# Moving the large SBUF buffers of a diffusion layer kernel to multiples of 1024 bytes

## The chip, the cores and the metric

The kernel runs on one core of one Trainium2 chip. The metric is the device time of one launch in microseconds, as the median of several runs.

## The reference

Two layers work on 256 latent tokens and 256 context tokens of width 1024. All of it is float32.

```python
for i in range(DEPTH):                                   # DEPTH = 2
    sh1, sc1, ga1, sh2, sc2, ga2 = ada_chunks(c, w_ada[i], b_ada[i])      # also for c_ctx
    h_l = modulate(rmsnorm(x, g_norm1[i]), sh1, sc1)     # h_c likewise, from ctx
    out_l, out_c = token_mixer(h_l, h_c, w_in[i], ...)   # attention, Fourier mixing, gates, w_out
    x = x + ga1 * out_l
    # context tokens pass through the experts in layer 0 only
    h2 = modulate(rmsnorm(x, g_norm2[i]), sh2, sc2)
    y = moe(h2, w_router, b_router, w_e_gate[i], w_e_up[i], w_e_down[i])  # 16 experts, top 2
    x = x + ga2 * y
return rmsnorm(x, g_final)
```

## The kernel before

Weights stream from HBM in pieces of 512 KB (two 128-row blocks of 512 columns). In the mixers and in layer 0's experts a piece lands in one of eight slots of `w_raw`, ScalarE rounds it into `w_hi`, VectorE subtracts to get `w_lo`, and TensorE does three float32r products with the two halves. Layer 1's experts skip the split: their 192 pieces land in a ring of 30 slots and TensorE reads them there as float32. The ring takes six slots of `ring_g` (at rG), then the sixteen of `ring16` (the bytes of `w_raw`, `w_hi` and `w_lo`), then the eight of `ring_h` (at rH), and a load waits until TensorE is done with the piece 30 before it. All SBUF addresses are given by hand: `place` hands out consecutive bytes, and most names are views into the few regions that it gave. The first free byte is 16481, so `base` is 16512, which is 128 past a multiple of 1024.

Of the kernel before, what the change touches and what calls it, by code (L numbers as in the profile page):

```python
# [7 lines left out]
F32 = mybir.dt.float32  # L8
# [7 lines left out]
P = 128  # L16
# [52 lines left out]
C_COLS = 2335  # L69
# [61 lines left out]
def build(nc, x, c, ctx_tok, c_ctx, w_ada, b_ada, g_norm1, w_in, lam_qk, g_subln, w_attn_out,  # L131
# [3 lines left out]

    base = -(-nc.sbuf_base // 64) * 64
    at = [base]

    def place(nbytes):  # L140
        o = at[0]
        at[0] += -(-nbytes // 32) * 32
        assert at[0] <= nc.sbuf_usable_end, (at[0], nc.sbuf_usable_end)
        return o

    def view(name, shape, dt, offset):
        return nc.alloc_sbuf_tensor_at(name, shape, dt, offset=offset)
# [3 lines left out]
    raw = view("w_raw", [P, RAW, CK, CW], F32, o_raw)  # L151
    whi4 = view("w_hi", [P, SPL, CK, CW], F32R, o_hi)
    wlo4 = view("w_lo", [P, SPL, CK, CW], F32R, o_lo)
    cst = view("cst", [P, C_COLS], F32, place(C_COLS * 4))
    rX, rH, rQ, rV, rG = place(16 * KB), place(32 * KB), place(32 * KB), place(16 * KB), place(32 * KB)
    X = view("x_feat", [P, KT, T], F32, rX)

# [84 lines left out]
    xT32 = view("xT32", [P, KT, P], F32, rG)  # L242

    def small(name, shape, dt=F32):
        return view(name, shape, dt, place(int(np.prod(shape[1:])) * 4))

    vrow = view("vrow", [P, P], F32, rV)
    vrow1 = view("vrow1", [P, P], F32, rV + KB)
    vec = [small(f"vec{i}", [P, V_ROWS]) for i in range(DEPTH)]
    mod = [small(f"mod{i}", [P, 48, 2]) for i in range(DEPTH)]  # L250
    sc1 = [small(f"sc1_{i}", [P, KT, 2]) for i in range(DEPTH)]
    sc2 = [small(f"sc2_{i}", [P, KT, 2]) for i in range(DEPTH)]
    csig = small("csig", [P, 16])
# [2090 lines left out]
```

## Time and profile before

| | |
|---|---|
| time, median of 3 runs | 1503.83 us (1499.17 to 1505.3) |
| span of the profiled execution | 1497.4 us |
| TensorE busy | 1388.3 us (93%) |
| VectorE busy | 797.8 us (53%) |
| ScalarE busy | 668.0 us (45%) |
| moved by DMA | 361.92 MB, mean 242 GB/s |
| chain that ended last | TensorE 83%, DMA 7%, VectorE 4%, ScalarE 4% |

The runs' times are of whole launches; the span is that of the one execution that the profiler took. The chain of waits is followed back from the last instruction, and its shares say which engine or transfer the end hung on.

### The profile page before, as it was taken

Reading aid. Unit: us, or ns where it says so; the run is one execution under the profiler, and the core shown is the slowest. Engines: PE = TensorE matmul, PEld = TensorE weight load, DVE = VectorE, ACT = ScalarE, POOL = GpSimd, SP = SyncE. Lnnn points to the kernel's source line nnn. Section 1 sums busy time; section 2 is a strip of 40 time slices with the busy share of each in tenths; the row PEclk is TensorE's granted clock in tenths of the full one; section 3 lists DMA queues with packets and bytes.
Section 4 is the critical chain, followed back from the end, with each engine's and each line's share of the span. In section 5 each row is a group of like instructions: output and inputs, shape, how many; then the busy total and the mean of one; then the engine's idle time right before and its main releaser. Section 6 shows DMA issues by size and latency. Waiting matters only on the chain.

```text
span 1497.4 us, 21622 instructions
## 1 busy us (share of the span) xinstructions
PE 1388.3 (93%) x8144; PEld 1054.0 (70%) x8144; DVE 797.8 (53%) x1319; ACT 668.0 (45%) x1105; POOL 170.0 (11%) x195
## 2 busy tenths in 40 slices
PE   4899999999998995899999996999998897999996
PEld 2777778885556874788888875998895696655652
DVE  2412354325774627899999976477338665111113
ACT  3632122234664316588888865563337643000001
POOL 5301110002320000041111111000000000000001
PEclk8899999999998996899999998999999998999997
DMA  9974564335872233699999985364331168999996
GB/s 372 339 274 141 194 237 158 86 98 196 255 225 85 87 110 139 205 399 382 402 381 371 370 320 181 99 189 147 99 125 59 68 226 318 415 415 415 415 415 253
DMA packets 117064, 361.92 MB, mean 242 GB/s; under 512 B 13938, under 2 KB 14259, under 8 KB 116338
## 3 DMA queue, kind: packets, MB, share of 16 engines
q1 hardware_dynamic: 91232, 272.81, 49.5%
q0 software_dynamic: 24992, 85.77, 15.9%
q10 hardware_dynamic: 754, 2.15, 0.4%
q8 instruction: 58, 0.95, 0.3%
q14 instruction: 28, 0.23, 0.0%
HBM read 341.38 MB, written 29.36 MB: 248 GB/s over the span
## 4 chain that ended last, share of the span: by engine, by line
PE 83%; DMA 7%; DVE 4%; ACT 4%; issue 1%; ACTq 0%; POOL 0%; SPq 0%; DVEq 0%; POOLq 0%
PE ps L602 19%; PE ps L604 18%; PE ps L603 18%; PE ps L1253 7%; PE ps L1275 3%; PE ps L880 3%; DMA w_raw<-in_w_ada 3%; PE ps L1056 2%; PE ps L1236 2%; PE ps L1033 2%; DMA ring<-in_w_e_down 1%; DMA ring_h<-in_w_e_down 1%; PE ps L1193 1%; PE ps L1044 1%; DMA w_raw<-in_w_in 1%
## 5 line engine op out<-in xcount | busy, mean ns | idle before, releaser
L598 DVE TENSOR_TENSOR w_lo<-w_raw,w_hi 128x1024 fp32r<-128x1024 f32 x224 | 270.4, 1222 | 318.9 <-ACT w_hi L594 317.4
L594 ACT ACTIVATE w_hi<-w_raw 128x1024 fp32r<-128x1024 f32 x224 | 235.7, 1058 | 332.4 <-PE ps L604 314.6
L602 PE MATMUL ps<-h_hi,w_hi 128*128 128x512 f32 (+1 forms) x704 | 249.4, 354 | 12.5 <-DVE h_lo L1772 6.9
L603 PE MATMUL ps<-h_lo,w_hi 128*128 128x512 f32 (+1 forms) x704 | 247.4, 351 | 0.0
L604 PE MATMUL ps<-h_hi,w_lo 128*128 128x512 f32 (+1 forms) x704 | 247.3, 351 | 0.0
L602 PEld LDWEIGHTS ps<-h_hi,w_hi 128*128 128x128 f32 x704 | 134.2, 191 | 35.0 <-DVE h_lo L1772 7.3
L604 PEld LDWEIGHTS ps<-h_hi,w_lo 128*128 128x128 f32 x704 | 134.1, 190 | 18.9
L603 PEld LDWEIGHTS ps<-h_lo,w_hi 128*128 128x128 f32 x704 | 134.2, 191 | 18.6
L598 DVE TENSOR_TENSOR w_lo_more<-w_raw,w_hi_more 128x1024 fp32r<-128x1024 f32 x96 | 114.3, 1220 | 3.6
L594 ACT ACTIVATE w_hi_more<-w_raw 128x1024 fp32r<-128x1024 f32 x96 | 100.9, 1060 | 21.9 <-PE ps L604 18.4
L565 POOL DMA_DIRECT2D w_raw<-in_w_ada x84 | 60.3, 727 | 337.5 <-PE ps L880 332.6
L1517 ACT ACTIVATE att_e<-ps,aneg 128x512 f32<-128x512 f32 (+1 forms) x96 | 58.3, 612 | 48.1 <-DVE aneg L1880 47.4
L1253 PE MATMUL ps<-ring,xT 128*64 128x256 f32 x560 | 65.2, 381 | 0.9 <-DMA ring<-in_w_e_up 0.9
L602 PE MATMUL ps<-w_hi,xg_hi 128*128 128x512 f32 x128 | 53.3, 416 | 4.8 <-DVE xg_lo L2166 4.8
L1253 PEld LDWEIGHTS ps<-ring,xT 128*64 128x64 f32 x560 | 40.2, 137 | 24.5 <-issue 6.1
L1879 DVE TENSOR_REDUCE amax<-ps 128x2 f32<-128x1024 f32 (+1 forms) x48 | 50.2, 1045 | 12.2 <-PE ps L1033 12.1
L1679 ACT ACTIVATE sg<-ps 128x256 f32<-128x256 f32 x16 | 6.1, 384 | 112.9 <-PE ps L1253 112.9
L1056 PEld LDWEIGHTS ps<-v_tok,att_at 128*128 128x128 f32 x320 | 39.3, 191 | 19.6 <-issue 12.9
L1033 PE MATMUL ps<-qk 64*128 64x512 f32 (+1 forms) x192 | 47.1, 569 | 6.1 <-ACT att_e L1517 4.7
L604 PE MATMUL ps<-w_hi,xg_lo 128*128 128x512 f32 x128 | 52.1, 407 | 0.0
L1056 PE MATMUL ps<-v_tok,att_at 128*128 128x128 f32 x320 | 48.3, 290 | 4.0 <-ACT att_at L1526 3.0
L603 PE MATMUL ps<-w_lo,xg_hi 128*128 128x512 f32 x128 | 52.0, 406 | 0.0
(325 smaller groups left out, 2552.2 us busy)
## 6 DMA issues: line engine op xcount, KB each, us to landing
w_raw<-in_w_ada POOLq DMA_DIRECT2D x84, 512.0 KB, 5.4
w_raw<-in_w_e_gate SPq DMA_DIRECT2D x64, 512.0 KB, 5.4
w_raw<-in_w_e_up SPq DMA_DIRECT2D x64, 512.0 KB, 7.5
w_raw<-in_w_e_down SPq DMA_DIRECT2D x64, 512.0 KB, 6.6
w_raw<-in_w_in SPq DMA_DIRECT2D x56, 512.0 KB, 3.8
ring<-in_w_e_up SPq DMA_DIRECT2D x40, 512.0 KB, 15.0
w_raw<-in_w_gate SPq DMA_DIRECT2D x32, 512.0 KB, 4.8
ring<-in_w_e_down SPq DMA_DIRECT2D x32, 512.0 KB, 15.3
```

What stands on the lines that cost most here:

```text
L565: sp.dma_start(ada_slot(m), w_chunk(w_ada[layer], CK * ch, CW * g)).then_inc(ada_in[m if m < AF else m % AB], 16)
L594: act.activation(whi(n), raw[:, slot(n), :, :], ACT.Copy).then_inc(hi_ready, 1)
L598: dve.tensor_tensor(wlo(n), raw[:, slot(n), :, :], whi(n).bitcast(F32), ALU.subtract).then_inc(lo_ready, 1)
L602: pe.matmul(acc, sh, mh, start=first, stop=False, skip_group_check=True)
L603: pe.matmul(acc, sh, ml, start=False, stop=False, skip_group_check=True)
L604: return pe.matmul(acc, sl, mh, start=False, stop=last, skip_group_check=True)
L880: m = pe.matmul(ps[r0:r0 + AROWS, 7, 0:AC], at_g, ada_slot(m_)[:, k, half * AC:(half + 1) * AC], start=first, stop=last, skip_group_check= ...
L1033: m = pe.matmul(ps[:, 2 * (j % 2) + m_, 0:keys(q)], QK[d, h, q * P:(q + 1) * P], QK[d, HEADS + h, 0:keys(q)], start=True, stop=True)
L1056: m = pe.matmul(ps[:, 6, 0:P], AT[:, t % 2, k * P:(k + 1) * P], V[:, k, h * P:(h + 1) * P], start=k == 0, stop=k == nk - 1, skip_group_che ...
L1253: m = pe.matmul(ps[HC * half:HC * (half + 1), 0 if kind == "g" else 1, 0:DE // 2], xT1[:, (e // 2) % 2, kt, HC * (e % 2):HC * (e % 2 + 1)] ...
L1517: act.activation(E[:, b, m_, 0:keys(q)], ps[:, 2 * b + m_, 0:keys(q)], ACT.Exp, bias=aneg[:, b, m_:m_ + 1], scale=ATT_SCALE, accum_out=asu ...
L1879: link(dve.tensor_reduce(amax[:, b, :], ps[:, 2 * b:2 * b + 2, 0:keys(q)], AX.X, ALU.max))
```

## The change

The constants (`cst`, 9340 bytes a partition) move from behind `w_lo` to the start. The regions begin at the next multiple of 1024 that leaves at least 512 bytes in front of it, and small tables go into that gap as long as they fit, otherwise behind the regions as before. All region sizes are multiples of 1024 bytes. Before, `w_raw`, `w_hi` and `w_lo` began 128 bytes past a multiple of 1024, and the regions rX, rH, rQ, rV and rG, behind the 9344 bytes of constants, 256 bytes past one. After, all eight begin at a multiple, and `w_raw` lies at 26624.

```diff
     base = -(-nc.sbuf_base // 64) * 64
-    at = [base]
+    o_cst = base
+    o_front = base + -(-C_COLS * 4 // 32) * 32
+    at = [-(-(o_front + 512) // 1024) * 1024]
+    front = [o_front, at[0]]
...
-    cst = view("cst", [P, C_COLS], F32, place(C_COLS * 4))
+    cst = view("cst", [P, C_COLS], F32, o_cst)
     rX, rH, rQ, rV, rG = place(16 * KB), place(32 * KB), place(32 * KB), place(16 * KB), place(32 * KB)
...
     def small(name, shape, dt=F32):
-        return view(name, shape, dt, place(int(np.prod(shape[1:])) * 4))
+
+        nbytes = -(-int(np.prod(shape[1:])) * 4 // 32) * 32
+        if front[0] + nbytes <= front[1]:
+            front[0] += nbytes
+            return view(name, shape, dt, front[0] - nbytes)
+        return view(name, shape, dt, place(nbytes))
```

## Rows read from the trace of the kernel before

**Rows 1.** Groups of instructions, 640 to 900 us: shapes xcount | busy us, mean ns | idle before
```profile
L598 DVE TENSOR_TENSOR w_lo<-w_raw,w_hi 128x1024 fp32r<-128x1024 f32 x84 | 100.6, 1220 | 7.3 <-ACT w_hi L594 6.1
L598 DVE TENSOR_TENSOR w_lo_more<-w_raw,w_hi_more 128x1024 fp32r<-128x1024 f32 x84 | 100.3, 1220 | 3.6
```

**Rows 2.** The chain of waits near its end: start us, length us, what
```profile
1445.80 15.56 DMA ring_h<-in_w_e_down
1461.85 19.95 DMA ring<-in_w_e_down
```

**Rows 3.** Layer 1's experts by stretch: PE, PEld, DVE, ACT, POOL busy, clock, DMA, GB/s
```profile
1360.00:1381.00 21.00, 21.00 (x157) 11.96 (x156) 2.92 (x5) 2.07 (x4) 1.95 (x2) 1.00 1.03 414
1381.00:1398.00 17.00, 17.00 (x134) 10.92 (x132) 2.66 (x5) 1.85 (x4) 0.97 (x1) 1.00 1.03 418
1398.00:1418.00 20.00, 20.00 (x154) 12.23 (x152) 2.65 (x5) 1.58 (x3) 0.97 (x1) 1.00 1.03 412
1418.00:1436.00 18.00, 18.00 (x141) 9.79 (x139) 2.66 (x5) 0.77 (x2) 1.95 (x2) 1.00 1.03 418
```

## The prediction

> The change moves addresses and nothing else: the same instructions, bytes, transfers and semaphores run in the same order. It can act in two places, then: in how long an engine takes over its operands, and in how fast transfers are written.
>
> Engines. The kernel before already works at two offsets. w_raw, w_hi and w_lo begin 128 bytes past a multiple of 1024, while w_hi_more and w_lo_more begin 256 bytes past one. The VectorE subtraction takes 1220 ns in both places [rows 1]. I expect nothing from the engines, and most of the span is TensorE work.
>
> Transfers. In layer 1's experts the stream of weights never pauses, and the chain of waits ends in its last two landings, 15.56 and 19.95 us [rows 2]; here the rate of the stream sets the end. Its ring of 30 slots passes through 16 slots at the 128-byte offset, then 14 at the 256-byte offset. By my count back from the last landing, the first kind fills the stretches at 1360 and 1398 us, the second those at 1381 and 1418 us. The rates are 414 and 412 GB/s against 418 and 418 [rows 3]: about 1.2% less at the odd offset. Of the 192 loads 102 go to those slots, 53.5 MB, which is 129.5 us at 413 GB/s and 127.9 at 418: 1.6 us less. In layer 0 the ada and mixer weights gain the same share of the few tens of microseconds in which TensorE waits for them, under 0.5 us. Layer 0's experts are bound by TensorE and give nothing. The sum is 2 us less, 1501.8 us, which is smaller than the spread of the three runs before.
>
> The strongest way to the other side: slightly earlier landings and other collisions in the memory shift the pauses of TensorE, its granted clock falls to half once more for some 10 us, and the kernel ends about 5 us later, at 1509 us.
>
> I predict 1501.8 us, range 1493 to 1508. Chances: faster by over 0.5% 0.20, within 0.5% 0.70, slower by over 0.5% 0.10.

## The result, and the profile after the change

| | before | after |
|---|---|---|
| time, median | 1501.50 us (1498.55 to 1505.3, 4 runs) | 1487.06 us (1485.89 to 1491.68, 4 runs) |
| ratio, 95% interval | 1 | 0.9908 (0.9878 to 0.9937) |
| span of the profiled execution | 1497.4 us | 1484.1 us |
| TensorE busy | 1388.3 us | 1375.4 us |
| VectorE, ScalarE busy | 797.8, 668.0 us | 796.2, 667.2 us |

The median before is now that of four runs. The change makes the kernel 0.9% faster, 14 us where 2 were forecast. Both kernels run 21622 instructions and move 361.92 MB. TensorE is busy for 12.9 us less, VectorE and ScalarE together for 2.4.

In the groups of instructions after the change, 640 to 900 us, VectorE's subtraction has not moved. These lines answer to [rows 1]:

```profile
L606 DVE TENSOR_TENSOR w_lo<-w_raw,w_hi 128x1024 fp32r<-128x1024 f32 x81 | 96.7, 1220 | 9.6 <-ACT w_hi L602 6.8
L606 DVE TENSOR_TENSOR w_lo_more<-w_raw,w_hi_more 128x1024 fp32r<-128x1024 f32 x80 | 95.1, 1219 | 3.0
```

The end of the chain of waits after the change, to be laid beside [rows 2]. The last two landings are as long as before and start 12 us sooner:

```profile
1433.65 15.44 DMA ring_h<-in_w_e_down
1449.58 20.03 DMA ring<-in_w_e_down
```

The stretches of [rows 3], moved 12 us forward with the work, after the change. The last figure of a line is GB/s; the 414 and 412 of every second stretch are gone:

```profile
1348.00:1369.00 21.00, 21.00 (x157) 12.35 (x157) 2.92 (x5) 2.07 (x4) 1.76 (x2) 1.00 1.03 418
1369.00:1386.00 17.00, 17.00 (x134) 10.81 (x132) 2.28 (x5) 1.85 (x4) 1.15 (x2) 1.00 1.03 418
1386.00:1406.00 20.00, 20.00 (x156) 12.50 (x156) 3.03 (x6) 1.58 (x3) 0.97 (x1) 1.00 1.03 418
1406.00:1424.00 18.00, 18.00 (x138) 9.50 (x136) 2.66 (x5) 0.77 (x2) 1.95 (x2) 1.00 1.03 418
```

So the forecast gain is there, and it is small: from the issue of the 31st of the 192 loads to the last landing the stream took 220.3 us before and takes 219.1 after. Most of the time came from elsewhere. TensorE runs the same 8144 matmuls in the same order in both traces, so the start of one and the same matmul can be compared:

| start of the same matmul, us | | | | | |
|---|---|---|---|---|---|
| before | 100.0 | 300.2 | 600.4 | 889.1 | 1210.1 |
| after | 100.4 | 296.3 | 589.9 | 875.4 | 1198.5 |
| difference | +0.4 | -3.9 | -10.5 | -13.7 | -11.6 |

At the last matmul of all (1489.0 and 1475.5 us) the difference is -13.5. Most of the gain builds up before 889 us, and in stretches where TensorE never pauses. The same 40 us of layer 0's mixer in the kernel before (TensorE's busy time first, its instructions in brackets; the granted clock is the third figure from the end):

```profile
300.00:340.00 40.00, 40.00 (x173) 32.25 (x172) 8.57 (x7) 12.36 (x15) 0.00 (x0) 1.00 0.33 100
```

and after it:

```profile
300.00:340.00 40.00, 40.00 (x178) 33.14 (x177) 8.58 (x7) 12.32 (x15) 0.00 (x0) 1.00 0.34 100
```

TensorE is busy throughout in both, at full clock, and gets through 178 matmuls instead of 173: each one takes less time. The timeline shows it one by one. Before (start us, length us):

```profile
309.75 0.40 PE L604 MATMUL ps<-h_hi,w_lo 128*128 128x512 f32 x1
309.99 0.39 PE L602 MATMUL ps<-h_hi,w_hi 128*128 128x512 f32 x1
310.22 0.40 PE L603 MATMUL ps<-h_lo,w_hi 128*128 128x512 f32 x1
...
311.86 0.39 PE L604 MATMUL ps<-h_hi,w_lo 128*128 128x512 f32 x1
```

After:

```profile
309.69 0.39 PE L612 MATMUL ps<-h_hi,w_lo 128*128 128x512 f32 x1
309.92 0.39 PE L610 MATMUL ps<-h_hi,w_hi 128*128 128x512 f32 x1
310.15 0.39 PE L611 MATMUL ps<-h_lo,w_hi 128*128 128x512 f32 x1
...
311.74 0.39 PE L612 MATMUL ps<-h_hi,w_lo 128*128 128x512 f32 x1
```

Nine matmuls take 2.11 us before and 2.05 us after, 234 ns against 228 ns from start to start. The lengths overlap, so the starts are what counts. Over the whole trace, from all start times at full clock, without the longer gaps:

| product (operand that moves, columns) | count | before, ns | after, ns |
|---|---|---|---|
| with `w_hi` or `w_lo` as weights, 512 columns | 1536 | 232.9 | 226.9 |
| with `w_hi` or `w_lo` moving, 512 columns | 960 | 232.7 | 227.4 |
| with `w_hi_more` or `w_lo_more` moving, 512 columns | 576 | 228.3 | 228.0 |
| with `w_hi` or `w_lo` as weights, 256 columns | 1152 | 119.2 | 119.9 |

1536 x 6.0 and 960 x 5.3 ns are 14.3 us; the 256-column products give 0.8 us back. Of the 512-column products only those change whose two operands lay at different offsets before, 128 and 256; where both lay at 256, the time was the short one already. The start of the kernel, the pauses, the clock and the end differ between the two traces as well, by up to 4 us in a stretch and in both directions. Added up over the whole trace they nearly cancel.

### The profile page after: what moved, and what is told of

It reads as the page before. It is cut to its first block, busy times and chain, and to the rows that moved or that the text cites. A ratio compares the mean times of both kernels' runs of the same rounds, so it can differ in the third digit from the quotient of the medians.

```text
span 1484.1 us, 21622 instructions
## 1 busy us (share of the span) xinstructions
PE 1375.4 (93%) x8144; PEld 1054.0 (71%) x8144; DVE 796.2 (54%) x1319; ACT 667.2 (45%) x1105; POOL 169.5 (11%) x195
## 2 busy tenths in 40 slices
DMA packets 117064, 361.92 MB, mean 244 GB/s; under 512 B 13938, under 2 KB 14259, under 8 KB 116338
## 4 chain that ended last, share of the span: by engine, by line
PE 82%; DMA 7%; DVE 4%; ACT 3%; issue 1%; POOL 1%; ACTq 0%; POOLq 0%; DVEq 0%
PE ps L610 18%; PE ps L612 18%; PE ps L611 18%; PE ps L1261 7%; PE ps L1283 3%; PE ps L888 3%; PE ps L1064 2%; PE ps L1041 2%; PE ps L1244 2%; DMA w_raw<-in_w_ada 2%; DMA ada_more<-in_w_ada 1%; DMA ring<-in_w_e_down 1%; DMA ring_h<-in_w_e_down 1%; PE ps L1201 1%; PE ps L1052 1%
## 5 line engine op out<-in xcount | busy, mean ns | idle before, releaser
L602 ACT ACTIVATE w_hi_more<-w_raw 128x1024 fp32r<-128x1024 f32 x96 | 100.6, 1059 | 20.5 <-PE ps L612 16.3
L888 PE MATMUL ps<-w_raw,cond 128*32 128x256 f32 x672 | 48.5, 387 | 3.1 <-DMA w_raw<-in_w_ada 3.1
L610 PE MATMUL ps<-w_hi_more,xg_hi 128*128 128x512 f32 x128 | 50.9, 397 | 0.5 <-DVE xg_lo L2174 0.5
```

What stands on the lines that cost most here:

```text
L602: act.activation(whi(n), raw[:, slot(n), :, :], ACT.Copy).then_inc(hi_ready, 1)
L610: pe.matmul(acc, sh, mh, start=first, stop=False, skip_group_check=True)
L888: m = pe.matmul(ps[r0:r0 + AROWS, 7, 0:AC], at_g, ada_slot(m_)[:, k, half * AC:(half + 1) * AC], start=first, stop=last, skip_group_check= ...
```

## The experiments

All are variants of the changed kernel, compared with the kernel before on the same chip. In each, the small tables fill what room is left; in those with a shift between two buffers, `most` also shares the bytes of `lsum`, to fit. These edits of the small tables are left out below. Offsets below are what lies past a multiple of 1024.

### hilo128: transfer targets aligned, w_hi and w_lo at 128

```diff
-    o_raw, o_hi, o_lo = place(RAW * 4 * KB), place(SPL * 4 * KB), place(SPL * 4 * KB)
+    o_raw = place(RAW * 4 * KB)
+    place(128)
+    o_hi, o_lo = place(SPL * 4 * KB), place(SPL * 4 * KB)
+    behind = [place(128)]
...
```

> w_raw (and with it the ring16 slots) begins at a multiple of 1024, w_hi and w_lo at 128 past one, the regions rX to rG at 256 past one as before: the kernel before, with its transfer targets aligned but not the operands of TensorE. Theory A (TensorE takes longer over a 512-column product when an operand begins 128 bytes past a multiple of 256: 2496 products, 5.2 to 6.0 ns each by the two traces, 14 us): 1499 to 1501 us, start-to-start time of those products 232 to 233 ns. Rival B (the landings of the weights were slow): the gain stays, 1487 to 1489 us.

1499.85 us (1497.81 to 1502.33); ratio to before 0.9992 (0.9982 to 1.0001). The products with `w_hi` and `w_lo` take 232.7 ns. So the gain is lost again with all transfers still aligned: the landings (rival B) were not the cause. The same 40 us as above:

```profile
300.00:340.00 40.00, 40.00 (x173) 32.22 (x172) 8.59 (x7) 12.36 (x15) 0.00 (x0) 1.00 0.32 100
```

### raw128: only w_raw at 128, all else at 256

```diff
+    at[0] += 128
...
-    o_raw, o_hi, o_lo = place(RAW * 4 * KB), place(SPL * 4 * KB), place(SPL * 4 * KB)
+    o_raw = place(RAW * 4 * KB)
+    place(128)
+    o_hi, o_lo = place(SPL * 4 * KB), place(SPL * 4 * KB)
...
```

> Only w_raw and the ring16 slots begin 128 bytes past a multiple of 1024; w_hi, w_lo and the regions rX to rG begin 256 past one. Theory A: 1487 to 1490 us, products at 227 ns, the stream of layer 1's experts about 1 per cent slower in the ring16 slots, which costs up to 2 us. Rival B: 1499 to 1501 us.

1488.29 us (1485.93 to 1488.91); ratio 0.9919 (0.9902 to 0.9935). The products take 226.9 and 227.5 ns. The stream of layer 1's experts (GB/s last) alternates again, as before the change, and from its 31st load to its last landing it takes 220.1 us:

```profile
1348.00:1369.00 21.00, 21.00 (x157) 12.10 (x158) 2.93 (x5) 2.06 (x4) 1.94 (x2) 1.00 1.03 413
1369.00:1386.00 17.00, 17.00 (x134) 10.82 (x132) 2.66 (x5) 1.85 (x4) 0.97 (x1) 1.00 1.03 418
1386.00:1406.00 20.00, 20.00 (x154) 12.34 (x152) 2.66 (x5) 1.58 (x3) 0.97 (x1) 1.00 1.03 412
```

### all256: every large buffer at 256

```diff
+    at[0] += 256
     front = [o_front, at[0]]
```

> Every large buffer begins 256 bytes past a multiple of 1024. Theory A (a multiple of 256 is enough): 1487 us, as after the change, products at 227 ns. Rival C (a multiple of 1024 is needed): slower than the changed kernel, up to 1500 us, products above 228 ns.

1486.22 us (1485.13 to 1488.98); ratio 0.9908 (0.9889 to 0.9927), as with the change itself. Products at 226.9 and 227.4 ns, the stream at 418 GB/s. A multiple of 1024 is not what was needed. raw128 is 2.1 us above it, near the size forecast for the landings, but the two intervals overlap. The traces are clearer on the stream alone, 218.6 us here against 220.1, while the spans of the two profiled executions are equal (1484.2 and 1484.1 us).

### all128: every large buffer at 128

```diff
+    at[0] += 128
     front = [o_front, at[0]]
```

> Every large buffer begins 128 bytes past a multiple of 1024, so that the two operands of each product lie at the same offset. Theory A (each address by itself matters): at least as slow as the kernel before, 1501 to 1508 us, and the products with w_hi_more and w_lo_more also rise from 227 to 232 ns or more. Rival D (what was slow is that the two operands lay at different offsets, 128 against 256): 1487 to 1490 us, products at 227 ns.

1494.26 us (1493.49 to 1497.04); ratio 0.9958 (0.9945 to 0.997). Neither number was hit. The products run at the short times, 226.9, 227.5 and 228.0 ns, so theory A, that each address by itself must be aligned, falls; the two operands only have to lie at the same offset:

```profile
300.00:340.00 40.00, 40.00 (x178) 33.16 (x177) 8.58 (x7) 12.65 (x16) 0.00 (x0) 1.00 0.32 104
```

Yet it is 8 us slower than all256, in two places, the first 100 us and the end, where TensorE waits for transfers. The same matmul starts at 100.1 us there and at 104.7 us here, and the distance then stays between 4.0 and 4.8 us until 1423 us, but for a few matmuls near 896 us; the rest comes after that. Of the first 4.6 us, some 1.7 are the granted clock, which in this kernel fell to half for 3.4 us at 98.4 us, and not in all256. The stream at the end takes 223.2 us from the 31st load to the last landing, against 218.6. The windows of this kernel (GB/s last):

```profile
0.00:40.00 40.00, 18.43 (x168) 10.34 (x168) 8.67 (x19) 13.54 (x24) 22.22 (x38) 0.83 0.97 349
...
1280.00:1330.00 50.00, 50.00 (x382) 30.27 (x380) 6.86 (x13) 4.90 (x10) 3.65 (x4) 1.00 1.03 409
```

and of all256:

```profile
0.00:40.00 40.00, 17.67 (x168) 10.22 (x168) 10.69 (x21) 15.73 (x28) 22.22 (x38) 0.83 0.97 371
...
1280.00:1330.00 50.00, 50.00 (x376) 29.97 (x374) 7.12 (x13) 4.51 (x9) 3.59 (x4) 1.00 1.03 418
```

### regions128: the other operand at 128

w_raw, w_hi and w_lo lie at 0, everything from rX on at 128.

```diff
     o_raw, o_hi, o_lo = place(RAW * 4 * KB), place(SPL * 4 * KB), place(SPL * 4 * KB)
+    behind = [place(128)]
...
```

> w_raw, w_hi and w_lo begin at a multiple of 1024, the regions rX to rG (h_hi, xg_hi, he_hi, w_hi_more and the slots ring_g and ring_h among what lies in them) 128 past one. Theory D (a 512-column product is slow when its two operands lie at different offsets modulo 256): the 2496 products with w_hi or w_lo take 232 to 233 ns and cost 14 us, those with w_hi_more, whose both operands are now at 128, stay at 227 to 228 ns; with the slower landings in the regions (up to 5 us in the kernel with all buffers at 128) 1500 to 1506 us. Rival E (only w_hi and w_lo themselves may not lie at the 128 offset; where the other operand lies is no matter, if it isn't 256): products 227 ns, 1488 to 1494 us.

1501.85 us (1498.02 to 1506.26); ratio 0.9993 (0.9976 to 1.0009). The products with `w_hi` and `w_lo`, now aligned themselves, take 232.8 ns, and those with `w_hi_more`, now at 128 together with their other operand, 228.6 ns. Theory D holds, rival E falls. Groups of TensorE in layer 0's experts in this kernel (busy us, mean ns); the mean length shows the same step, 395 to 396 against 390 to 392 in the second and third products:

```profile
L618 PE MATMUL ps<-w_hi,xg_lo 128*128 128x512 f32 x112 | 44.3, 396 | 0.0
L617 PE MATMUL ps<-w_lo,xg_hi 128*128 128x512 f32 x112 | 44.2, 395 | 0.0
L618 PE MATMUL ps<-w_hi_more,xg_lo 128*128 128x512 f32 x112 | 43.9, 392 | 0.0
L617 PE MATMUL ps<-w_lo_more,xg_hi 128*128 128x512 f32 x112 | 43.7, 390 | 0.0
```

The stream alternates the other way round, since now the slots of `ring_g` and `ring_h` are the ones at 128:

```profile
1362.00:1383.00 21.00, 21.00 (x155) 12.49 (x156) 3.08 (x6) 2.07 (x4) 1.17 (x2) 1.00 1.03 418
1383.00:1400.00 17.00, 17.00 (x134) 10.87 (x130) 2.23 (x4) 1.47 (x3) 1.73 (x2) 1.00 1.03 413
```

### hilo64: w_hi and w_lo at 64

As hilo128, with `place(64)` in front of `o_hi` and `place(192)` behind `o_lo`.

> As the kernel with w_hi and w_lo alone at the 128 offset, but with them at 64: w_raw at a multiple of 1024, w_hi and w_lo 64 past one, the regions rX to rG 256 past one. Theory D as it stands (any difference modulo 256 costs the same): products 232 to 233 ns, 1498 to 1502 us. Theory D2 (only a difference of 128 costs): products 227 ns, 1486 to 1489 us. A value between or above both says that the cost goes with the difference.

1488.19 us in a single run, so there is no interval. The time is that of D2, but the products say something else: with `w_hi` or `w_lo` as weights 233.3 ns at 512 columns, with them moving 229.4 ns, and the 256-column products 115.3 ns instead of 119.9. By start times the kernel loses 7.7 us on all256 by 883 us and has most of it back in layer 1 (1.9 us behind at 1237 us). So the cost does go with the offset in a way that depends on the shape, and neither theory's rule holds at 64 bytes. Most of what it has back are 1152 products of 256 columns at 4.6 ns less each, 5 us; the clock gave some 2 us more.

## Why the prediction was wrong

The prediction said that the kernel would gain 2 us, from faster landings, and nothing from its engines. It gained 14 us (1501.50 to 1487.06 us, ratio 0.9908, interval 0.9878 to 0.9937). **The main cause is TensorE:** 2496 products of 512 columns in float32r (the type of the two halves into which a float32 operand is split) had one operand 128 bytes and the other 256 bytes past a multiple of 1024, and took 232.8 ns each from start to start. With both at the same offset they take 227 ns; that is 14.3 us in sum. It is shown from both sides. With only `w_hi` and `w_lo` put back to 128, transfer targets aligned, the kernel took 1499.85 us at 232.7 ns a product. With `w_hi` and `w_lo` aligned and only the other operands at 128, it took 1501.85 us at 232.8 ns. With everything at 256 it took 1486.22 us at 227 ns, and with everything at 128 the products again took 227 ns, though the kernel took 1494.26 us, mostly since its transfers were slower. What inside TensorE or the memory makes unequal offsets cost 6 ns was not found out.

Step by step:

- *"I expect nothing from the engines."* This is the step that failed: the term put at nothing was worth 14 us. It was argued from one engine: VectorE's subtraction took 1220 ns at both offsets, and it still does (1220 and 1219 ns after). TensorE was not asked, though the sentence itself says that most of the span is TensorE's work. The kernel before held the answer in the same view and the same stretch (640 to 900 us; busy us, mean ns, for products with the same second operand):

```profile
L604 PE MATMUL ps<-w_hi,xg_lo 128*128 128x512 f32 x112 | 44.4, 396 | 0.0
L603 PE MATMUL ps<-w_lo,xg_hi 128*128 128x512 f32 x112 | 44.2, 394 | 0.0
L604 PE MATMUL ps<-w_hi_more,xg_lo 128*128 128x512 f32 x112 | 43.9, 392 | 0.0
L603 PE MATMUL ps<-w_lo_more,xg_hi 128*128 128x512 f32 x112 | 43.8, 391 | 0.0
```

  The products with `w_hi` and `w_lo` are 3 to 4 ns longer than those with the `_more` buffers, in lines with no idle time before them. A step of 1% on the engine that bounds the kernel is more than 10 us. The full step, 5 to 6 ns, is seen in the start times, since the lengths of pipelined matmuls overlap.
- *The stream of layer 1's experts is slower into slots at the 128-byte offset.* Right, and about as large as said: 1.6 us were forecast, and the stream, from its 31st load to its last landing, went from 220.3 to 219.1 us. The rates 414, 418, 412, 418 GB/s became 418 throughout. With only `w_raw` back at 128 the alternation returned (413, 418, 412), the stream took 220.1 us, and the kernel took 1488.29 us, 2.1 us over the kernel with everything at 256 (stream 218.6 us), though the intervals of the two overlap. With the other 14 slots at 128 instead, the two rates changed places. With every slot at 128 the stream ran at 409 to 410 GB/s throughout.
- *The early weights gain under 0.5 us.* They gained nothing that shows: the same matmul starts at 100.0 us before and at 100.4 us after, although the products ahead of it were 1 us shorter in sum. The offset of these targets can matter, but not that of `w_raw` alone. The same matmul starts at 100.1 us with everything at 256, at 100.6 with only `w_raw` at 128, at 102.1 with only the other regions at 128 (this kernel also has the slow products, about 1 us by then), and at 104.7 with everything at 128. Why both together cost more than each alone was not found out.
- *The other side, a further fall of the granted clock.* It came in layer 1's mixer, about as large as said there, and was made up for elsewhere. From the matmul at 889 us to one at 1243 us the gain shrank from 13.7 to 11.2 us. The same work, before the change and then after it (granted clock third from the end):

```profile
889.00:1244.00 355.00, 326.23 (x2080) 280.07 (x2079) 204.00 (x372) 176.90 (x333) 10.71 (x11) 0.98 0.42 138
```

```profile
876.00:1233.00 357.00, 327.90 (x2078) 283.19 (x2076) 204.04 (x372) 177.03 (x334) 10.63 (x11) 0.96 0.41 136
```

  The clock was at its lower level (half) for 17 us of this work before and for about 27 us after. The products of this stretch gained 1.6 us in sum, so the lower clock and longer pauses took back 4 us. That this stretch gives back part of the gain is read from the traces alone; no run isolated it. Over the whole execution the clock was at its lower level for 114 us before and for 108 us after, so the clock accounts for at most 3 of the 14 us (half of the 6 us).

## What to carry to other kernels

Before saying that an address or a layout costs an engine nothing, look at the engine that bounds the kernel, and there at the start-to-start time of back-to-back instructions in a stretch without pauses: 6 ns in 233 were worth 14 us here. For float32r products of 512 columns, give the two operands the same offset (all at 0, or all at 256), and do not let an odd-sized table, here 9344 bytes of constants, lie between them. Begin large transfer targets at a multiple of 256 bytes: a multiple of 1024 gave nothing more (1487.06 us against 1486.22 with everything at 256).

## What the runs showed of the hardware

- A float32r product of 128 x 128 weights and 512 columns started every 227 ns with both operands at the same offset (0, 128 or 256 bytes past a multiple of 1024), and every 233 ns with one at 128 and the other at 0 or 256, whichever of the two moved. The recorded length of the weight load stayed at 188 ns. Products of 256 columns did not suffer (119.2 against 119.9 ns). A difference of 256 between the two operands was not tried.
- With `w_hi` and `w_lo` at 64 and the other operand at 256, in a single run of 1488.19 us, 256-column products took 115.3 ns, less than with equal offsets (119.9), and 512-column products 229 to 233 ns, depending on which operand moved (233.3 ns with the weights at 64). This was not expected and is not explained.
- A transfer of 4096-byte rows into slots 128 bytes off ran at 409 to 410 GB/s for a whole stream and at 412 to 414 where such slots took turns with aligned ones, against 418 GB/s into aligned ones. Over the first 40 us the rate was 371 GB/s with every buffer at 256, 370 with `w_raw` alone at 128, 356 with the other regions alone at 128, and 349 with every buffer at 128.
- VectorE took 1219 to 1220 ns for its 1024-element subtraction, in the stretch from 640 to 900 us, at every combination of offsets that the kernels before and after contain.
